# Silu activations in a convolution stage, and a later softmax-sum exchange in attention, on eight cores

### Which function is being tuned?

```python
D_MODEL, BATCH, SEQ, N_HEADS, HEAD_DIM = 2048, 4, 4096, 16, 64
DILATED_PATTERNS = ((128, 1), (512, 4), (2048, 16))   # (window, dilation)

def hybrid_layer(x, norm_g, w_in, conv_w, conv_b, conv_norm_g, conv_norm_b,
                 conv_pw_w, conv_pw_b, q_norm_g, k_norm_g, w_out):
    bsz, s, _ = x.shape
    h = rms_norm(x, norm_g)
    z = h @ w_in
    a_val, a_glu, a_gate, q, k, v, b_gate = jnp.split(z, SPLIT_POINTS, axis=-1)

    u = a_val * jax.nn.sigmoid(a_glu)
    u = causal_depthwise_conv(u, conv_w, conv_b)          # width 31
    u = jax.nn.silu(layer_norm(u, conv_norm_g, conv_norm_b))
    u = u @ conv_pw_w + conv_pw_b
    y_a = u * jax.nn.silu(a_gate)

    q = rms_norm(q.reshape(bsz, s, N_HEADS, HEAD_DIM), q_norm_g)
    k = rms_norm(k.reshape(bsz, s, N_HEADS, HEAD_DIM), k_norm_g)
    v = v.reshape(bsz, s, N_HEADS, HEAD_DIM)
    o = dilated_attention_mixture(q, k, v).astype(x.dtype)  # sum of three patterns over one sum of weights
    y_b = o.reshape(bsz, s, ATTN_WIDTH) * jax.nn.silu(b_gate)

    return x + jnp.concatenate([y_a, y_b], axis=-1) @ w_out
```

### Which lines change?

In the conv stage ScalarE computes both silus with its Silu function: the gates straight from PSUM into `mixT`, the swish straight into `swb`. Before, ScalarE made a tanh (and, for the swish, a halved linear term) and VectorE combined them. The halved constants and the buffers of the two parts go. The loads of chunk c back from DRAM are issued after the store of chunk c+1. In attention `den` and `rden` have 64 partitions of 16 instead of 128 of 8; a pair's reciprocal stands two steps later, the scale two steps later, the two products with the accumulators one step later; `acc` has six buffers (three pairs) instead of four, and the waits for its reuse follow.

```diff
...
@@ -210,20 +208,20 @@
     assert p1 <= SB_END - 16384 - 1024
     cvy, py = region([("y", 1, [128, 32, 256], F32)], arena)
     y = cvy["y"]
-    gth, pe_ = mem.at("gth", [128, TB], F32, py)
     cvb, pc = region([("ybf", 2, [128, 4, 256], BF16), ("ysq", 2, [128, 4, 256], BF16), ("th", 1, [128, TB], F32),
-                      ("ubf", 2, [128, 4, 264], BF16), ("us", 2, [128, 4, 264], BF16), ("wt", 2, [128, 144, 32], BF16)], pe_)
-    lnb, pl = region([("th2", 2, [128, 4, 256], F32), ("vp", 2, [128, 4, 256], F32), ("mean", 1, [128, 256], F32),
+                      ("ubf", 2, [128, 4, 264], BF16), ("us", 2, [128, 4, 264], BF16), ("wt", 2, [128, 144, 32], BF16)], py)
+
+    lnb, pl = region([("mean", 1, [128, 256], F32),
                       ("tmp", 1, [128, 256], F32), ("rstd", 1, [128, 256], F32), ("swb", 2, [128, 4, 256], BF16),
-                      ("swT", 1, [128, 8, TB], BF16)], pe_)
+                      ("swT", 1, [128, 8, TB], BF16)], py + 16384)
     qb, pq = region([("qsq", 2, [128, TB], BF16), ("qln", 1, [128, TB], F32)], pl)
     assert max(pc, pq) <= SB_END - 8192
-    atb, pa = region([("bth", 1, [128, TB], F32), ("inv", 1, [128, TB], F32), ("den", 2, [128, 2, 8], F32),
-                      ("rden", 2, [128, 2, 8], F32)], arena)
+    atb, pa = region([("bth", 1, [128, TB], F32), ("inv", 1, [128, TB], F32), ("den", 2, [64, 2, 16], F32),
+                      ("rden", 2, [64, 2, 16], F32)], arena)
 
     otb, _ = region([("xr", 6, [128, 512], F32), ("ot", 4, [128, 512], F32)], pa)
     atb2, pa = region([("kTw", 2, [128, 3 * TB], BF16), ("vt", 2, [128, NVT, 132], BF16), ("pt", 6, [128, 1024], BF16),
-                       ("acc", 4, [128, TB], F32), ("sgb", 2, [128, TB], BF16)], pa)
+                       ("acc", 6, [128, TB], F32), ("sgb", 2, [128, TB], BF16)], pa)
     atb.update(atb2)
     assert pa <= SB_END - 8192
 
...
@@ -691,9 +685,7 @@
 
         def gate(c):
             e.wait_ge(*P.full(("gate", blk, c)))
-            if c:
-                e.wait_ge(*P.done(("gate", blk, c - 1)))
-            e.activation(out=gth[:], in_=pair(("gate", blk, c))[:], func=AF.Tanh, scale=0.5).then_inc(*gth_made.tick(blk, c))
+            e.activation(out=mixT[:, c, :], in_=pair(("gate", blk, c))[:], func=AF.Silu).then_inc(*P.freed(("gate", blk, c)))
 
         for c in range(8):
             if c:
@@ -708,6 +700,8 @@
                          scale=0.5).then_inc(*P.freed(("glu", blk, c)))
             if c:
                 squares(c - 1)
+        if blk == 2:
+            e.wait_ge(*h_stored.at())
         gate(0)
         gate(1)
         squares(7)
@@ -719,18 +713,13 @@
         for c in range(8):
             i = c % 2
             if c >= 2:
-                e.wait_ge(*swish_made.at(blk, c - 2))
+                e.wait_ge(*sw_stored[i].at(blk, c - 2))
             e.wait_ge(*y_scaled.at(blk, c))
             for g in range(4):
                 n = 4 * c + g
-                m = e.activation(out=lnb["th2"][i][:, g, :], in_=y[:, n, :], func=AF.Tanh, scale=vec05[:, 0, n:n + 1],
-                                 bias=vec05[:, 1, n:n + 1])
-            m.then_inc(*th2_made.tick(blk, c))
-            for g in range(4):
-                n = 4 * c + g
-                m = e.activation(out=lnb["vp"][i][:, g, :], in_=y[:, n, :], func=AF.Identity, scale=vec025[:, 0, n:n + 1],
-                                 bias=vec025[:, 1, n:n + 1])
-            m.then_inc(*vp_made.tick(blk, c))
+                m = e.activation(out=lnb["swb"][i][:, g, :], in_=y[:, n, :], func=AF.Silu, scale=vecq[:, 1, n:n + 1],
+                                 bias=vecq[:, 2, n:n + 1])
+            m.then_inc(*swish_made.tick(blk, c))
             if c < 5:
                 gate(3 + c)
 
@@ -756,11 +745,6 @@
             e.wait_ge(*taps_made.at())
         tap_weights(0)
         tap_weights(1)
-        def gated(c):
-            e.wait_ge(*gth_made.at(blk, c))
-            e.scalar_tensor_tensor(out=mixT[:, c, :], in0=gth[:], scalar=1.0, in1=pair(("gate", blk, c))[:],
-                                   op0=ALU.add, op1=ALU.mult).then_inc(*P.freed(("gate", blk, c)))
-
         for c in range(8):
             ub = cvb["ubf"][c % 2]
             if blk == 2 and c % 4 == 0:
@@ -794,12 +778,7 @@
                 taken(c - 1)
             if 1 <= c < 7:
                 tap_weights(c + 1)
-        if blk == 2:
-            e.wait_ge(*h_stored.at())
-        gated(0)
-        gated(1)
         taken(7)
-        gated(2)
         mean, rstd, tmp = lnb["mean"], lnb["rstd"], lnb["tmp"]
         e.wait_ge(*P.full(("S", blk)))
         e.wait_ge(*P.full(("Q", blk)))
@@ -822,19 +801,8 @@
                 e.wait_ge(*rstd_made.at(blk))
             e.tensor_tensor(out=yc, in0=yc, in1=each(rstd), op=ALU.mult).then_inc(*y_scaled.tick(blk, c))
 
-        scaled(0)
         for c in range(8):
-            i = c % 2
-            if c < 7:
-                scaled(c + 1)
-            e.wait_ge(*vp_made.at(blk, c))
-            e.wait_ge(*th2_made.at(blk, c))
-            if c >= 2:
-                e.wait_ge(*sw_stored.at(blk, c - 2))
-            e.scalar_tensor_tensor(out=lnb["swb"][i][:], in0=lnb["th2"][i][:], scalar=1.0, in1=lnb["vp"][i][:], op0=ALU.add,
-                                   op1=ALU.mult).then_inc(*swish_made.tick(blk, c))
-            if c < 5:
-                gated(3 + c)
+            scaled(c)
 
     def pw_dve(e, blk):
         for c in range(8):
@@ -844,7 +812,7 @@
             e.wait_ge(*P.full(key))
             for q in range(4):
                 out = mixT[:, co, :].rearrange("p (s q j) -> p q s j", q=4, j=64)[:, q]
-                m = e.scalar_tensor_tensor(out=out, in0=by_steps(pair(key)[:, 256 * q:256 * q + 256]), scalar=pwb05[:, co:co + 1],
+                m = e.scalar_tensor_tensor(out=out, in0=by_steps(pair(key)[:, 256 * q:256 * q + 256]), scalar=pwb[:, co:co + 1],
                                            in1=out, op0=ALU.add, op1=ALU.mult)
             m.then_inc(*P.freed(key))
 
@@ -863,18 +831,23 @@
             for q in range(4):
                 e.dma_start(out=us[32 * q:32 * q + 32], in_=u_s[c % 2, :, :, q, :].rearrange("g c j -> c g j")
                             ).then_inc(*(u_in[c % 2].tick(blk, c) if q == 3 else u_in[c % 2].tick(blk, c, q)))
-        for c in range(8):
-            e.wait_ge(*swish_made.at(blk, c))
-            if c >= 2:
-                e.wait_ge(*sw_in.at(blk, c - 2))
-            elif blk == 3:
-                e.wait_ge(*sw_in.at(2, c + 6))
-            e.dma_start(out=sw_s[c % 2].rearrange("q c g j -> (q c) g j"), in_=lnb["swb"][c % 2][:]).then_inc(*sw_stored.tick(blk, c))
-            e.wait_ge(*sw_stored.now())
-            for g in range(4):
-                e.dma_start(out=lnb["swT"][32 * g:32 * g + 32, c, :].rearrange("p (q j) -> p q j", q=4),
-                            in_=sw_s[c % 2, :, :, g, :].rearrange("q c j -> c q j")
-                            ).then_inc(*(sw_in.tick(blk, c) if g == 3 else sw_in.tick(blk, c, g)))
+
+        for c in range(9):
+            if c < 8:
+                e.wait_ge(*swish_made.at(blk, c))
+                if c >= 2:
+                    e.wait_ge(*sw_in.at(blk, c - 2))
+                elif blk == 3:
+                    e.wait_ge(*sw_in.at(2, c + 6))
+                e.dma_start(out=sw_s[c % 2].rearrange("q c g j -> (q c) g j"), in_=lnb["swb"][c % 2][:]
+                            ).then_inc(*sw_stored[c % 2].tick(blk, c))
+            if c:
+                b = c - 1
+                e.wait_ge(*sw_stored[b % 2].at(blk, b))
+                for g in range(4):
+                    e.dma_start(out=lnb["swT"][32 * g:32 * g + 32, b, :].rearrange("p (q j) -> p q j", q=4),
+                                in_=sw_s[b % 2, :, :, g, :].rearrange("q c j -> c q j")
+                                ).then_inc(*(sw_in.tick(blk, b) if g == 3 else sw_in.tick(blk, b, g)))
 
 
     def q_pe(e, blk):
@@ -1026,7 +999,7 @@
                 values(k - LAG)
 
     def acc_of(hp, h):
-        return atb["acc"][hp % 2 * 2 + h]
+        return atb["acc"][hp % 3 * 2 + h]
 
     def half_of(ap, c):
 
@@ -1048,8 +1021,8 @@
             if k >= LAG and (k - LAG) % 3 == 2:
                 hp, c, _ = step_of(k - LAG)
                 key = ("o", blk, hp, 0, c)
-                if hp >= 2:
-                    e.wait_ge(*mixb_made.at(blk, hp - 2, 0))
+                if hp >= 3:
+                    e.wait_ge(*mixb_made.at(blk, hp - 3, 0))
                 e.wait_ge(*P.full(key))
                 e.copy(out=half_of(acc_of(hp, 0)[:], c), in_=bank(4).rearrange("p (s x) -> p s x", s=4)).then_inc(*P.freed(key))
             if k % 3 == 0 and k:
@@ -1064,7 +1037,7 @@
     def attn_dve(e, blk):
         if blk == 2:
             e.wait_ge(*masks_in.at())
-        for k in range(NSTEP + LAG + 8):
+        for k in range(NSTEP + LAG + 10):
             for h in range(2):
                 if k < NSTEP:
                     _, c, pat = step_of(k)
@@ -1075,24 +1048,24 @@
```

(34 more changed lines are left out.)

### What did one profiled run look like?

One profiled execution on the slowest core, in us unless ns is written; L12 is line 12 of the kernel. 1 busy time (PEld: TensorE's weight loads), 2 busy tenths in 40 slices (PEclk: granted clock), 3 DMA queues, 4 the chain that ended last, 5 costly groups with the idle time before them and its releaser, 6 DMA issues.

```text
span 1776.3 us, 28104 instructions; the slowest of 8 cores (1750.4 to 1776.3 us)
## 1 busy us (share of the span) xinstructions
PE 1612.3 (91%) x10912; PEld 835.1 (47%) x10912; DVE 690.1 (39%) x803; ACT 631.0 (36%) x800; POOL 39.2 (2%) x39
## 2 busy tenths in 40 slices
PE   0899999999999989997999799989999898989999
PEld 0444444444444445542356564434555343656544
DVE  1442323323113325271257573133433614667521
ACT  2535435335023101183257560001113832766200
POOL 0000000000000000000000000000000000000000
PEclk9999999999999989998999899989999999999999
DMA  9994344550094171767745749991716784685694
GB/s 214 208 218 113 89 105 100 142 144 32 6 158 81 34 111 37 108 114 168 131 101 142 175 108 233 247 215 31 126 38 103 155 179 63 151 176 144 124 257 119
DMA packets 183889, 230.84 MB, mean 130 GB/s; under 512 B 40016, under 2 KB 138320, under 8 KB 179408
## 3 DMA queue, kind: packets, MB, share of 16 engines
q1 hardware_dynamic: 104096, 140.50, 30.3%
q0 software_dynamic: 68272, 71.60, 27.0%
q10 hardware_dynamic: 11392, 16.95, 2.9%
HBM read 253.80 MB, written 46.66 MB: 169 GB/s over the span
## 4 chain that ended last, share of the span: by engine, by line
PE 64%; DMA 18%; ACT 7%; DVE 5%; issue 5%; SPq 1%; ACTq 0%; DVEq 0%; POOLq 0%
PE PP L592 12%; PE PP L426 11%; PE PP L442 9%; PE PP L1192 9%; DMA wbuf<-w_in 7%; DMA sw_s<-swb 4%; PE PP L1015 4%; PE PP L980 3%; PE PP L672 3%; PE PP L889 3%; PE PP L620 3%; PE PP L999 3%; DMA den<-acc 2%; ACT pt L1046 2%; PE PP L392 1%
## 5 line engine op out<-in xcount | busy, mean ns | idle before, releaser
L592 PE MATMUL PP<-hT,wbuf 128*128 128x512 bf16 x1536 | 345.9, 387 | 15.1 <-DVE ubf L783 6.9
L592 PEld LDWEIGHTS PP<-hT,wbuf 128*128 128x128 bf16 x1536 | 152.1, 99 | 200.8 <-issue 30.9
L1046 ACT ACTIVATE pt<-PP 128x1024 bf16<-128x1024 f32 x192 | 186.0, 1021 | 150.0 <-PE PP L980 89.3
L1192 PE MATMUL PP<-wbuf,mixT 128*128 128x512 bf16 x1024 | 223.4, 381 | 6.0 <-DVE mixT L1098 6.0
L1192 PEld LDWEIGHTS PP<-wbuf,mixT 128*128 128x128 bf16 x1024 | 100.4, 98 | 128.1 <-issue 9.6
L1073 DVE TENSOR_TENSOR pt<-pt,masks 128x1024 bf16<-128x1024 bf16 x192 | 131.7, 689 | 73.2 <-ACT pt L1046 73.1
L889 PE MATMUL PP<-hT,wbuf 128*128 128x512 bf16 x512 | 122.5, 396 | 17.2 <-DVE mixT L927 17.2
L426 PE MATMUL PP<-wbuf,hTB 128*128 128x512 bf16 x512 | 116.3, 387 | 19.1 <-DMA wbuf<-w_in 19.1
L707 ACT ACTIVATE th<-PP 128x1024 f32<-128x1024 f32 x16 | 16.4, 1024 | 326.7 <-PE PP L592 326.7
L1015 PE MATMUL PP<-hT,wbuf 128*128 128x512 bf16 x512 | 129.7, 387 | 2.0 <-DVE mixT L847 2.0
L534 DVE SCALAR_TENSOR_TENSOR kTo<-PP,qkg,kln 128x1024 bf16<-128x1024 f32 x32 | 41.1, 1284 | 202.5 <-ACT kln L498 202.5
(11 more groups left out here) (93 smaller groups left out, 1581.3 us busy)
## 6 DMA issues: line engine op xcount, KB each, us to landing
wbuf<-w_in POOLq DMA_DIRECT2D x23, 2048.0 KB, 25.0
xt<-xe SPq DMA_DIRECT2D x64, 512.0 KB, 8.0
wbuf<-w_out POOLq DMA_DIRECT2D x8, 2048.0 KB, 19.9
xr<-xe SPq DMA_DIRECT2D x128, 128.0 KB, 6.1
out<-ot ACTq DMA_DIRECT2D x128, 128.0 KB, 7.1
kTw<-kT_s SPq DMA_DIRECT2D x16, 768.0 KB, 7.3
v_s<-vnat SPq DMA_DIRECT2D x8, 1056.0 KB, 11.6
vt<-v_s SPq DMA_DIRECT2D x16, 528.0 KB, 4.9
```

The source lines that it names most:

```text
L592: m = e.matmul(pair(key)[:, half * 512:half * 512 + 512], lhsT=wb[:, ck, (c % 4) * 128:(c % 4) * 128 + 128], rhs=hTA[:, ck, half * 512:hal ...
L1046: e.activation(out=atb["pt"][(2 * k + h) % 6][:], in_=pair(key)[:], func=AF.Exp, scale=0.125).then_inc(*P.freed(key))
L1192: m = e.matmul(bank(b), lhsT=mixT[:, c, tt * 128:(tt + 1) * 128], rhs=wb[:, c, :], start=(c == 0), stop=(c == 15))
```

### What were the times without the change?

| | |
|---|---|
| median of 3 runs | 1791.74 us (1790.47 to 1795.47) |
| profiled execution, its own time | 1777.84 us |
| its span, slowest core (core 2) | 1776.3 us (other cores 1750.4 to 1768.5) |
| TensorE matmul busy | 1612.3 us (91%) |
| VectorE busy | 690.1 us (39%) |
| ScalarE busy | 631.0 us (36%) |
| granted TensorE clock, core 2, mean | 0.975 |

### What was predicted before the run?

TensorE was taken to bound the kernel, busy 1612.3 of 1776.3 us. Gains of 16 us in attention and 6 us in the conv stage, 22 us off 1791.74, gave 1770 us, range 1752 to 1789.

### Faster or slower?

The edit cost 1.2% of the run time.

The changed kernel is slower: 1813.69 us (median of 4, 1805.36 to 1823.86) against 1791.87 us, ratio 1.0121 (95% interval 1.0079 to 1.0163). In a second, longer set of runs beside other kernels the ratio was 1.0055 (1.0021 to 1.0089). Some executions of every kernel here are disturbed and far longer; the ratios leave them out. The loss is real in both sets, its size lies between about 10 and 22 us.

What follows compares the result with a forecast made beforehand.

Steps and rivals of the forecast that it cites:

- the sum: Whole kernel: 16 us from attention and 6 us from the conv stage, 22 us off 1791.74.
- Attention's 8 us a block: Mid-attention: VectorE's waits for the sums' DMA shrink, holding TensorE up less; 8 us a block, 16 in all.
- The step: Mid-attention: placing the reciprocal two steps, about 6 us, later leaves some 3.6 of VectorE's 9.63 us idle.
- Half as many pieces: Sums' DMA in attention, 14.63 us once in the chain: half as many pieces should shorten the transfer; no separate size.
- The conv stage's 3 us a block: Conv stage: later loads let the swish store go ahead of the previous chunk's loads; 3 us a block, 6 in all.
- The strongest other way: Key and value loads fall into the 2 MB weight load, sums stay late, ScalarE blocked at last silu delays q; 1793 us.

### Why was the prediction wrong?

**The main cause was no term of the sum.** The prediction added a saving inside attention (8 us a block) to one in the conv stage (3 us a block). It counted what the later steps save inside attention and put what they delay at its end at nothing. Moving a pair's reciprocal and scale two steps (6 us) later shifts the last two exchanges past the end of attention, and the output projection needs their products. TensorE's wait for them rose from 3.2 and 3.6 us a block (mean of the cores) to 10.3 and 10.4, and the output stages grew from 159.4 and 115.3 to 169.3 and 123.0 us. With only the steps put back, the stages were 159.6 and 115.8 us, the waits 3.1 and 3.7 us, and the kernel took 1.0005 times the time before (0.996 to 1.005), where the whole change gave 1.0121 (1.0079 to 1.0163) and, in a second set of runs, 1.0055 (1.0021 to 1.0089). The last interval overlaps that of the steps put back; the mean span of the eight cores, over the same executions, parts the two: 0.5 us above the kernel before with the steps put back, 13.5 us with the whole change, 10.9 us with the attention part alone. This is the main cause of the slowdown, shown by undoing it alone and by making it alone.

Most of the delay is the shift itself. Before, the seventh pair's reciprocal stood 6.8 us ahead of the end of the values' matmuls, after 0.8 us (mean of the cores, in each block): these are the two steps. From it to the last scale the two exchanges took 25.5 and 25.9 us before and 26.7 and 26.9 us after. So about 6 of the 7 us a block are the shift, and about 1 us is exchanges that take longer.

Inside the two exchanges the slow transfer changed places. The seventh pair's inverses now go out while a 2 MB weight load runs. On core 2, the sync queue and GpSimd's queue before and then after:

```profile
1052.58 0.36 SPq L1171 DMA_DIRECT2D d_s<-rden  x1
1054.19 1.11 SPq L1177 DMA_DIRECT2D inv<-d_s  x2
...
1057.18 1.14 POOL L1323 DMA_DIRECT2D wbuf<-w_out  x1 [84.29 <-PE PP L1015]
```

```profile
1051.69 1.14 POOL L1294 DMA_DIRECT2D wbuf<-w_out  x1 [80.05 <-PE PP L988]
...
1053.30 0.63 SPq L1146 DMA_DIRECT2D d_s<-rden  x1
1061.71 1.10 SPq L1152 DMA_DIRECT2D inv<-d_s  x2
```

After, the load behind the 8 KB store is issued 8.4 us later, where it followed 1.6 us later before. On all eight cores and in both blocks this store landed after 5.9 to 8.3 us where the weight load had started 1.6 or 2.2 us ahead of it, and after 1.5 to 3.4 us where the weight load started 4.0 or 4.6 us behind it. The eighth pair's sums, which met the weight load before (5.00 us of idle ahead of their reciprocal), no longer hold VectorE up; as VectorE works in order, their reciprocal stands behind the seventh pair's late scale instead. The Trainium skill, "DMA: Bandwidth & Descriptors", section "Queues, rings and completion order", says that each DMA engine takes turns between the queues by packets; the trace agrees in so far as a small store beside a weight load is delayed by several us (7.6 and 8.4 us to the next issue), not held until the load ends.

**Attention's 8 us a block did not come.** The step said: of VectorE's 9.63 us idle for the sums, 6 us of later placing take away the most. The idle for the sums did go, but 9.34 us of idle for the inverses stood in its place, since now the store of the inverses fell into the weight load (issued 1.8 us after it) instead of the read of the sums. Over the whole run, on the mean of the cores, VectorE's idle for the sums went from 24.4 to 0.2 us and its idle for the inverses from 23.0 to 61.0 us, and TensorE's waits for VectorE in attention only from 14.3 to 13.2 us. Attention took 151.7 and 150.9 us against 151.2 and 151.2. With the attention part alone it took 149.7 and 150.6, so the gain is at most 0.6 to 1.5 us a block, not 8. The collision is with one load that takes 22.8 us to land (25.2 us before); a shift of 6 us only chose which leg of the exchange it hit.

**Half as many pieces did not shorten the transfer.** The sums' transfers took a median of 2.7 us to land before and 7.2 us after on core 2. With 64 pieces at the early steps it was 2.9 us. So the number of pieces did nothing that shows, and the later step made it worse: the sync queue, which waits in order for the reciprocal, now issues the next pair's key and value loads straight ahead of the sums. The prediction had said that the sums leave closer behind these loads, and took off too little for it. The same page and section of the Trainium skill says that each engine consumes the descriptors of one ring in order; the 2.9 and 7.2 us with the same pieces agree, though no run here parts order within the queue from plain sharing of the engines.

**The conv stage's 3 us a block did not come either.** The prediction saw that the last silu still waits for a store and that ScalarE would then stand in the way of q. It held that the store would go out sooner, and so counted a small gain. The q stages were 122.3 and 120.3 us against 118.8 and 115.6; in the second set of runs 119.6 and 121.0. That is a loss of 1 to 5 us a block, though its size is not firm: with the attention part alone, whose conv stage is the old one, they were 118.1 and 118.2 us. The store did go sooner: the one beside the weight load was issued at 790.98 us on core 2 and the silu that waited for it began at 799.86 us, where such a store had taken 16.36 us. But the next store was issued only at 808.51 us, when the loads back of two chunks earlier had landed, and in the chain a load back of 13.83 us (core 1) stands where the store stood. Before, VectorE did the waiting, and ScalarE was ahead: its first squares were ready at 801.8 us on core 2. After, ScalarE waited 7.86 and 8.76 us for two stores and had them ready at 813.7 us. TensorE's wait for VectorE fell by 4 and 3 us a block, its wait for ScalarE rose by 9 and 7. With eight swish buffers in place of two the q stages took 108.7 and 109.0 us, and the kernel was faster than before, 0.9965 (0.9941 to 0.9989). So the two-buffer wait, not the silus, held the stage; it was already there in the kernel before, on the other engine (the kernel before with eight buffers was not measured). Timed by itself the conv part cost nothing that can be told: with the attention steps put back beside it the ratio was 1.0005.

**The strongest other way** was named as 1793 us, by collisions of loads and by ScalarE blocked at the last silu. Both happened in part. ScalarE did hold q back, and in mid-attention VectorE idled as long as before (9.34 us for 9.63), by the store of the inverses in the weight load rather than by key and value loads, which met that load before as well. But both only cancel the gains. What made the kernel slower than before, the end of attention, is not in it, and so it stopped at 1793 us.

What stays open: why the first set of runs gave 1.0121 and the second 1.0055. The shares are taken from stage times of single executions, so a few us a stage are not to be leaned on: the profiled execution of the kernel before had a mean span of 1763.1 us, where the executions behind the ratios have 1769 us in the later sets. The order of the causes rests on the runs that undo each. What the six accumulator buffers and the later issue of the loads back do by themselves was not measured.

### What carries over to other kernels?

When a waiting instruction is moved later in a loop to hide a transfer, follow its last iteration out of the loop: there nothing hides the delay, and whatever starts next pays it, here 7 us a block. A stall that comes from one large load need not be cured by a shift smaller than that load; here it moved to the next leg of the exchange. When work moves from one engine to another, its waits move with it, so ask what stands behind them in the new engine's order: here 66 us less work on two engines bought nothing, and six more buffers for one tile bought some 16 us against the same kernel without them.

### What did the runs show of the hardware?

Silu costs what Tanh costs here: four passes of 128x256 take 2.06 us and one of 128x1024 from PSUM 1.00 us, the same as the tanh passes they replace, with one table load of 1.28 us at the change from the exponential to the silus, as there was to tanh. One such load came on top, ahead of the second block's first gate (11 in the run on core 2, 10 before).

A wait of TensorE cost more than its own length. After its idle of 9.04 us in the q stage of the kernel before, core 2 ran 16 matmuls in 6.41 us, at a granted clock of 0.56 of full, near the lower level (1.2 GHz); the same number takes 3.61 us elsewhere in that stage at 1.00, the upper level (2.4 GHz). With eight swish buffers the stage had no such idle, the granted clock was 1.00 on the mean of the cores, and TensorE's busy time in it was 102.3 us in each block, against 104.2 and 104.5 in the changed kernel.
